# Fewer filler products around the post-norm statistics of a two-layer decoder trunk

## The edit

At each of the six post-norms the fillers ahead of the statistics go from 3 to 1 and those behind them from 12 to 1. The last product of each group still raises `bank_free`.

```diff
         def post_stat(l, i):

             pe.wait_ge(postsq_ready.sem, postsq_ready.after(l, 8 * i + 5))
-            hold_clock(4, 3).then_inc(bank_free.sem, 1)
+            hold_clock(4, 1).then_inc(bank_free.sem, 1)
             for m in (0, DT_ - 1):
                 if m == 0:
                     pe.wait_ge(sqsum_ready.sem, sqsum_ready.after(l, 6 * i + 6))
...
                 for b in range(2):
                     q = pe.matmul(PS[:, b, T:T + HALF_T], ONES[:], SQ[:, m, b * HALF_T:(b + 1) * HALF_T], start=(m == 0), stop=(m > 0))
             q.then_inc(stat_ready.sem, 1)
-            hold_clock(6, 12).then_inc(bank_free.sem, 1)
+            hold_clock(6, 1).then_inc(bank_free.sem, 1)
```

## The program it belongs to

```python
def _rmsnorm(x, w):
    xf = x.astype(jnp.float32)
    y = xf * lax.rsqrt(jnp.mean(xf * xf, axis=-1, keepdims=True) + EPS)
    return (y * w.astype(jnp.float32)).astype(x.dtype)

def _swiglu(x, wg, wu, wd):
    return (jax.nn.silu(x @ wg) * (x @ wu)) @ wd

def _layer(x, s_hg, s_ssm, s_conv, lb, gains, w_in, conv_w, conv_b, dt_bias, a_log, d_skip, hg_norm_w, ssm_norm_w, w_out, f1g, f1u, f1d, f2g, f2u, f2d):
    h = x + 0.5 * _rmsnorm(_swiglu(_rmsnorm(x, gains[0]), f1g, f1u, f1d), gains[1])
    m, s_hg, s_ssm, s_conv = _mixer(_rmsnorm(h, gains[2]), lb, s_hg, s_ssm, s_conv, w_in, conv_w, conv_b, dt_bias, a_log, d_skip, hg_norm_w, ssm_norm_w, w_out)
    h = h + _rmsnorm(m, gains[3])
    h = h + 0.5 * _rmsnorm(_swiglu(_rmsnorm(h, gains[4]), f2g, f2u, f2d), gains[5])
    return h, s_hg, s_ssm, s_conv
```

## Where the time went without the edit

| | |
|---|---|
| time, median of 3 runs | 1755.16 us (1755.07 to 1756.76) |
| the profiled execution | 1757.84 us |
| its span | 1756.0 us |
| TensorE busy | 1711.6 us, 97% |
| VectorE busy | 987.4 us, 56% |
| ScalarE busy | 795.5 us, 45% |
| share of TensorE in the chain of waits that ended last | 84% |
| mean granted clock of TensorE | 0.994 |
| HBM traffic | 142 GB/s over the span |

### Profiler output for the unedited kernel

One profiled execution on the slowest core, in us unless ns is written; L12 is line 12 of the kernel. 1 busy time (PEld: TensorE's weight loads), 2 busy tenths in 40 slices (PEclk: granted clock), 3 DMA queues, 4 the chain that ended last, 5 costly groups with the idle time before them and its releaser, 6 DMA issues.

```text
span 1756.0 us, 32478 instructions
## 1 busy us (share of the span) xinstructions
PE 1711.6 (97%) x14050; PEld 1632.3 (93%) x14050; DVE 987.4 (56%) x1220; ACT 795.5 (45%) x974; POOL 254.1 (14%) x159
## 2 busy tenths in 40 slices
PE   8999999999999999999999999999999999999998
PEld 7999999988886999999999999999888879999998
DVE  6445346758586555454364443568495874644533
ACT  5454235433475454542354442444334753644423
POOL 0111000032313002110011110000504220111100
PEclk9999999999998999999999999999999999999999
DMA  5444443554545434444434544344545364345442
GB/s 156 153 156 143 144 147 119 159 151 133 163 148 143 138 105 154 146 155 144 151 115 146 158 150 143 109 151 147 157 123 177 121 181 139 104 145 164 144 145 77
DMA packets 237499, 250.37 MB, mean 143 GB/s; under 512 B 6936, under 2 KB 221664, under 8 KB 237398
## 3 DMA queue, kind: packets, MB, share of 16 engines
q1 hardware_dynamic: 199280, 230.18, 41.2%
q10 hardware_dynamic: 38118, 18.72, 3.8%
HBM read 228.36 MB, written 20.52 MB: 142 GB/s over the span
## 4 chain that ended last, share of the span: by engine, by line
PE 84%; DVE 7%; ACT 4%; issue 2%; DMA 2%; ACTq 0%; SPq 0%; DVEq 0%
PE PS L1651 25%; PE PS L1653 25%; PE PS L1652 25%; ACT WH L694 1%; DVE ACC L1347 1%; DMA ssm_sample<-SIN 1%; DVE WL L1119 1%; PE PS L1903 1%; PE PS L1768 1%; DVE MS L1259 1%; PE PS L1684 1%; DVE X L1264 1%; PE PS L2044 1%; PE PS L2026 1%; PE PS L1892 1%
## 5 line engine op out<-in xcount | busy, mean ns | idle before, releaser
L1119 DVE TENSOR_TENSOR WL<-RAW,WH 128x2048 fp32r<-128x2048 f32 x198 | 461.0, 2328 | 422.9 <-ACT WH L694 422.6
L1651 PE MATMUL PS<-XH,WH 128*128 128x320 f32 x2140 | 676.7, 316 | 7.9 <-ACT KF L829 2.6
L1653 PE MATMUL PS<-XH,WL 128*128 128x320 f32 x2140 | 661.7, 309 | 0.0
L1652 PE MATMUL PS<-XL,WH 128*128 128x320 f32 x2140 | 661.5, 309 | 0.0
L694 ACT ACTIVATE WH<-RAW 128x2048 fp32r<-128x2048 f32 (+1 forms) x202 | 383.0, 1896 | 522.3 <-PE PS L1653 522.0
L1651 PEld LDWEIGHTS PS<-XH,WH 128*128 128x128 f32 x2140 | 402.1, 188 | 35.2 <-issue 16.3
L1652 PEld LDWEIGHTS PS<-XL,WH 128*128 128x128 f32 x2140 | 402.3, 188 | 2.0 <-issue 0.2
L1653 PEld LDWEIGHTS PS<-XH,WL 128*128 128x128 f32 x2140 | 402.1, 188 | 0.0
L1651 PE MATMUL PS<-HH,WH 128*128 (+1 forms) x1054 | 329.1, 312 | 2.0 <-ACT SP L694 0.9
L1653 PE MATMUL PS<-HH,WL 128*128 (+1 forms) x1054 | 325.7, 309 | 0.0
L1652 PE MATMUL PS<-HL,WH 128*128 (+1 forms) x1054 | 325.7, 309 | 0.0
(11 more groups left out here) (315 smaller groups left out, 1576.3 us busy)
## 6 DMA issues: line engine op xcount, KB each, us to landing
RAW<-w_in SPq DMA_DIRECT2D x52, 1024.0 KB, 5.3
RAW<-ffn_w_gate SPq DMA_DIRECT2D x44, 1024.0 KB, 5.3
RAW<-ffn_w_up SPq DMA_DIRECT2D x44, 1024.0 KB, 5.3
RAW<-ffn_w_down SPq DMA_DIRECT2D x44, 1024.0 KB, 4.9
RAW<-w_out SPq DMA_DIRECT2D x16, 1024.0 KB, 5.0
SIN<-state_ssm SPq DMA_DIRECT2D x16, 512.0 KB, 4.2
ssm_sample<-SIN SPq DMA_DIRECT2D x16, 512.0 KB, 4.8
SIN<-state_hgrn ACTq DMA_DIRECT2D x12, 512.0 KB, 5.0
```

The lines of the kernel that those rows point to most:

```text
L1119: V.tensor_tensor(WL[:, slot, :], RAW[:, slot, :], WH[:, slot, :].bitcast(F32), ALU.subtract).then_inc(lo_ready.sem, 1)
L1651: pe.matmul(out, wh, hi, start=first, stop=False)
L1652: pe.matmul(out, wh, lo, start=False, stop=False)
L1653: return pe.matmul(out, wl, hi, start=False, stop=last_)
```

## Timing with the edit

About level: a run takes 0.42% more time than it did.

| | before | after |
|---|---|---|
| time, median | 1755.12 us (6 runs, 1753.63 to 1756.76) | 1762.78 us (6 runs, 1760.02 to 1765.80) |
| ratio after to before | | 1.0042, 95% interval 1.0031 to 1.0052 |
| the profiled execution, its span | 1757.84 us, 1756.0 us | 1765.80 us, 1763.9 us |
| mean granted clock of TensorE | 0.994 | 0.986 |

The kernel became slower by 7.7 us, 0.42%. The page of the kernel after: its span, and each engine's busy time, share and instructions.

What follows compares the result with a forecast made beforehand. TensorE was taken to bound the kernel nearly everywhere except around each post-norm; no direct gain, about 5 us lost to clock falls at five post-norms and a few tenths at the last gave 1760 us, 8 in 10 between 1754.5 and 1767.

Steps and rivals of the forecast that it cites:

- None of the removed work is on the path, so nothing is gained directly: At the six post-norms, the 2 fillers taken ahead of the statistics and 11 behind are off the path; direct gain nothing.
- The idle stretch was forecast as about 3.2 us: Behind the statistics at the first post-norm, TensorE's idle time goes from 0.57 us to about 3.2 us.
- Most of the five post-norms with dense work behind them have a fall: At most of these five post-norms, the longer idle stretch now brings TensorE's clock down for the work behind it.
- 3 to 6 us of work at half rate, less about 1 us of small gaps, so 0.5 to 2 us each: Behind each of five post-norms: half rate costs 1.5 to 3 us, the column-by-column stage's gaps absorb part; net 0.5 to 2.
- The last post-norm adds a few tenths: At the sixth post-norm, with only short transposes behind it, the change adds a few tenths of a us.
- about 5 us: Sum of the net losses at the five post-norms with dense work behind them, 0.5 to 2 us at each.
- 3 us of idle is not enough for a fall: Behind the statistics, about 3 us idle leaves the clock up and all else on time: 1755 us; no separate chance given.

## Afterwards

### Why the prediction was right, and what it had wrong in its parts

**The main cause.** The kernel became 7.7 us slower (1755.12 to 1762.78 us) because TensorE, without the fillers behind the post-norm statistics, is idle 3.03 us there in place of 0.57 us (3.20 in place of 0.74 at the last), and its granted clock then falls to 1.2 GHz while the dense products of the next stage run. In the trace after the change this happened at all six post-norms and lengthened the stretches behind them by 1.90, 0.48, 1.03, 2.00, 0.89 and 0.64 us, 6.94 us where the spans differ by 7.9 us. What ties it to the clock and not to the idle time is a second execution of the same kernel: at one post-norm it idled the same 3.03 us, the clock stayed at full speed, the dense products showed 0.31 us each in place of 0.47 us, and the stage took 16.45 us as before the change.

**"None of the removed work is on the path, so nothing is gained directly": right at five of six.** At the first five post-norms it was 4.60 us from the statistics to the first dense product before and after, and the statistics started as long behind the last dense product of the sub-layer as before. At the last post-norm the three fillers ahead did hold the statistics up: from the last dense product to the first transpose it was 5.48 us before and 5.26 us after, and 5.26 us too with the fillers ahead cut alone. So 0.22 us was gained there. The other removed products, some 17 us of work, came back as no time at all. The idle stretch was forecast as about 3.2 us; the figures that the forecast names (261.82 less 258.57 less one filler of 0.24) give 3.0 us, and 3.03 us was measured.

**"Most of the five post-norms with dense work behind them have a fall": right, and a little low.** Over two traces of the change 11 of 12 post-norms had one, the last ones included; of the five with dense work behind them it was 5 and 4. With the twelve fillers behind the statistics cut to one and the three ahead kept, it was 6 of 6 and 1760.45 us against 1755.58 us; with the three ahead cut to one and the twelve kept, 0 of 6 and 1754.14 us. So the group behind the statistics carries the effect. That the other group matters once the first is gone is neither shown nor excluded.

**"3 to 6 us of work at half rate, less about 1 us of small gaps, so 0.5 to 2 us each": right.** By the granted clock of the stretches (a clock of 0.50 and 0.71 over two stretches of 4 us is low for about 6.3 us, 6.1 of them in the work) the first post-norm had about 6.1 us of work at the low level. Half of that is 3.0 us, and 1.90 us came out: the stage waits for its columns one by one, and a late TensorE uses up those waits, 1.1 us of them. In the kernel before, that stage has about as much to give: from its first product to its last pair of ones-products it takes 11.86 us, and at the 1.42 us of each of its last columns it would take an estimated 10.8. At the second, with about 3.0 us at the low level, half is 1.5 us and 0.48 us came out, so 1.0 us was absorbed. At the third, where the fall came only after the work had begun, 3.4 us gave 1.03 us, so 0.7 us was absorbed. The Trainium skill, "TensorE: Matmul & The Clock Gate", section Terms, puts the penalty of throttled time at that time times one less the ratio of the clock, which is half of it here. The traces here show less than that at each of the three stages, by 0.7 to 1.1 us, so for this stage, with waits of its own, it is an upper bound.

**"The last post-norm adds a few tenths": right in kind.** Counted from the last dense product, it added 0.32 us in the first trace and 0.06 us in the second, against dense stages with 0.5 to 2.0 us. That is what was left of 0.54 and 0.28 us lost to the clock once the 0.22 us of the fillers ahead was gained. (Counted from the statistics, which start 0.32 us earlier after the change, it is 0.64 and 0.38 us.)

**The sum, "about 5 us": right at the post-norms, too low for the whole.** 1760 us was forecast and 1762.78 us measured, inside the range of 1754.5 to 1767. The sum took five post-norms at about 1 us each. Counted from the last dense product, the six cost 6.6 us in one trace and 4.1 us in the other, so the mean of the two, 5.4 us, is close to the forecast. The rest, up to the 6.7 and 7.7 us by which the medians differ in the two comparisons, lies outside the post-norms or in executions without a trace, and its cause stays open. What the traces show is how far the remaining stretches differ from one execution to the next. The first mixer (from the first post-norm's stage to the second's statistics) took 362.1 us before and 363.6 us after, with the clock at its lower level for about 10.2 us of it in both; in the other traces it took 359.9 us with none at that level, 360.2 to 361.2 with 3.4 us, and 362.8 with 17 us. So falls in the mixer go with a longer mixer, but they do not explain the 1.5 us between the first two. At the start of the kernel before, the products show the lower level, then the higher one for some microseconds (the fillers at 13.59 us), then the lower one again until about 22 us. In four of the six traces with fewer fillers they show the lower level all the way to about 24 us, and the first post-norm's statistics come 1.2 to 1.7 us later than in the kernel before. The kernel before took 1752.99 to 1759.82 us over 31 runs; in the six traces with fewer fillers, the part of the span outside the post-norms differs from that of the kernel before by -3.5 to +1.9 us.

**The rival, "3 us of idle is not enough for a fall": wrong, and by more than was thought.** With six fillers right behind the statistics TensorE idled 1.91 us, and still the clock fell at two of six post-norms; the kernel took 1759.16 us. I had expected no fall there, since the kernel before idles 2.4 us at its start without a visible one. That was no bound. The clock column shows 1.00 there, but the transposes right behind that stretch and the fillers ahead of it show 421 ns each, where such 128-column products show about 275 ns at the higher level: TensorE was at the lower level already and had nothing to fall from. And the same idle stretch brings a fall at one place and none at the next. With the same six fillers held back until the inverse root was ready, so that TensorE idled 1.12 and 0.53 us, there was no fall at all and the kernel took 1756.60 us, not told apart from before. The Trainium skill, same page, section "Why this matters for your kernels", advises against idle gaps over about 3 us between bursts. The 3.03 us gap (3.20 at the last post-norm), with 11 falls out of 12, agrees; the 1.91 us gap, with 2 out of 6, shows that a shorter one is not safe, and there the measurement decides.

### What to carry to other kernels

Products that nobody reads can be worth their place. A saving in busy time off the path is worth nothing, so ask instead what the engine does in the time that they fill and what clock the work behind them will find, and multiply by the number of times. Check for each place whether the fillers delay anything: here they did at one of six, by 0.22 us. Where such fillers are to be thinned, put them where they cut the wait in two instead of at its start: six in the middle left the time where it was within its uncertainty, six at the start cost 0.22%. Price a fall by the products' durations at the low level and subtract the waits that the stage has anyway, and look at more than one place or execution before you call an idle stretch harmless. Read the level from the durations of the products as well as from the clock column, above all at the start of a kernel.

### What the runs showed of the hardware

- The granted clock takes two levels here, 1.00 and 0.50; a 320-column float32 product shows 0.31 us at one and 0.47 us at the other, and products follow each other every 0.15 and 0.27 us.
- The same idle stretch, between the same instructions, brings a fall in one place and none in another: 2 of 6 at 1.91 us, 11 of 12 at 3.03 us, 0 of 6 at 1.12 and 0.53 us with 1.6 us of fillers between them (at the last post-norm the stretches are 2.08, 3.20, and 1.12 and 0.70 us).
- A fall can come after the dense work has begun again: with six fillers right behind the statistics the products at the second post-norm began at 639.75 us, showed 0.31 us at 639.98 us, and 0.47 us at 642.30 us.
- The kernel before has such falls too, near its start and in the mixer, and its executions spread over 6.8 us (1752.99 to 1759.82), of the size of the effect.
- At the start the clock column shows 1.00 up to 12 us in the kernel before while 128-column float32 products show 421 ns, their duration at the lower level (275 ns at the higher one). In four of the six traces with fewer fillers it shows 1.00 up to 24 us while dense products show 0.47 us.
